# Recurrence and local attention: transfers moved to other points of a step, and DVE operations reordered

## The diff under test

In the recurrence, the load of v gets one more wait (for the first half-level of the inversion of tile `f`). The load of `a` moves behind the store of the output and waits for the residual products (`e`); the load of `r` waits in addition for the second state product (`z`), and the load of `g` goes last and waits for the first solve (`u`). On DVE, the first masking goes ahead of the small maximum `kmax`, the seeds go ahead of the second copy of `u`, and the second turn goes ahead of the second state sum. In local attention, the third and fourth quarters of q and k are loaded at steps 2 and 4 rather than ahead of step 0, the first four v tiles are loaded two by two around the first quarter, and POOL issues the second and third bias tables when steps 2 and 4 have been reduced.

```diff
--- before.py
+++ after.py
@@ -857,18 +857,25 @@
                         if b:
                             b.need("bv")
                             b.need("trans")
+                        if f:
+                            f.need("w", 1)
                         sp.dma_start(v_in[n.t % 2][:], p_view[2, :, :, tokens(n.t)]).then_inc(s_in_v[n.t % 2], 16)
                         load(n.t + 1, "sw", 4, ["scan"])
                         load(n.t + 1, "k", 1, ["kp"])
                         load(n.t + 1, "kkr", 6, ["at", "bt"])
-                        load(n.t + 1, "a", 5, ["am", "ap"])
                     if b:
                         b.need("yout")
                         b.did(sp.dma_start(y_view[:, :, tokens(b.t)], yv[b.t % 2][:]), "stored", 16)
-                    if f:
+                    if n:
+                        if f:
+                            f.need("e")
+                        load(n.t + 1, "a", 5, ["am", "ap"])
+                        if f:
+                            f.need("z", 1)
+                        load(n.t + 1, "r", 0, ["rt", "rk"])
+                    if f:
+                        f.need("u", 1)
                         load(f.t, "g", 3, ["yout"])
-                    if n:
-                        load(n.t + 1, "r", 0, ["rt", "rk"])
                     if f and f.t == TILES - 1:
                         for reader in ("at", "rt", "ap", "bt", "kt", "dec"):
                             f.need(reader)
@@ -1130,9 +1137,12 @@
                         key_gains(n, f)
                     if n:
                         n.need("ksum")
+                        if f:
+                            masked(f, 1)
                         n.did(dve.tensor_scalar(kss[:], PS[0:64, 6, 0:128], 1e-24, None, ALU.max), "kmax")
                     if f:
-                        masked(f, 1)
+                        if not n:
+                            masked(f, 1)
                         a_evict(f, 3)
                     if b:
                         m_next(b, 1)
@@ -1205,15 +1215,15 @@
                         a_evict(n, 1)
                         less_unit(n, f, 1)
                         a_evict(n, 2)
+                    if n:
+                        seeds(n, f)
                     if f:
                         half_u(f, 1)
                     if n:
-                        seeds(n, f)
                         turn_seed(n, 0)
+                        turn_seed(n, 1)
                     if f:
                         m_sum(f, 1)
-                    if n:
-                        turn_seed(n, 1)
 
                 run(dve, step)
 
@@ -2265,16 +2275,20 @@
         eng.wait_ge(s_scores, 4 * last + 4)
 
     def sync(sp, beside):
-        for b in range(4):
-            if b == 0:
-                for i in range(4):
-                    first, dil, rows = TILES[i]
-                    sp.dma_start(vt[i][0:rows, :], v_rows[first:first + rows, :]).then_inc(s_vt[i], 16)
+        def load_qk(b):
             for i in range(2):
                 sp.dma_start(qk[i][:, :, columns(b)],
                              qk_dram[i].rearrange("(j p) t -> p j t", p=128)[:, :, columns(b)]).then_inc(s_qk[b], 16)
+
+        for b in range(2):
+            for i in (2 * b, 2 * b + 1):
+                first, dil, rows = TILES[i]
+                sp.dma_start(vt[i][0:rows, :], v_rows[first:first + rows, :]).then_inc(s_vt[i], 16)
+            load_qk(b)
         loaded = 4
         for t in range(NS):
+            if t in (2, 4):
+                load_qk(1 + t // 2)
             while loaded < len(TILES) and loaded <= max(n for _, _, n in STEPS[min(t + 3, NS - 1)][5]):
                 first, dil, rows = TILES[loaded]
                 if loaded >= NV:
@@ -2291,6 +2305,8 @@
         pool.wait_ge(s_skew, 16 * NG)
         for g in range(NG):
             heads = slice(g * HEADS, (g + 1) * HEADS)
+            if g:
+                pool.wait_ge(s_reduced, 4 * (2 * g + 1))
             pool.dma_start(table[g][:], skewed[:, heads, 0:256]).then_inc(s_table[g], 16)
         for b in range(4):
             pool.wait_ge(s_qk[b], 32)
```

## The computation

```python
def step(S, inp):                       # first block: recurrence, 16 heads of 64
    r_t, w_t, k_t, v_t, kk_t, a_t = inp
    sa = jnp.einsum('bhvk,bhk->bhv', S, -kk_t)
    S = (S * w_t[:, :, None, :]
         + sa[..., None] * (kk_t * a_t)[:, :, None, :]
         + v_t[..., None] * k_t[:, :, None, :])
    y_t = jnp.einsum('bhvk,bhk->bhv', S, r_t)
    return S, y_t
...
for window, dilation in ((128, 1), (512, 4), (2048, 16)):     # second block: 8 heads of 64
    o_i, lse_i = dilated_window_attention(q, k, v, rel_bias, window, dilation)
...
mix = jax.nn.softmax(jnp.stack(lses, axis=0), axis=0)
o = jnp.einsum('gbsh,gbshd->bshd', mix, jnp.stack(outs, axis=0))
```

## The kernel as it stood

| what | value |
|---|---|
| median of three runs | 3130.23 us (3127.43 to 3136.4) |
| the profiled execution's own time | 3121.84 us |
| its span | 3120.1 us |
| mean granted clock of TensorE | 0.967 |
| PE busy | 2900.5 us (93%) |
| DVE busy | 1602.7 us (51%) |
| ACT busy | 1079.2 us (35%) |
| POOL busy | 620.0 us (20%) |
| DMA, mean rate over the span | 105 GB/s |

### Its profile

How to read it: one execution, slowest core, us unless ns; L and a number is a source line. 1 busy time by engine, 2 the same in 40 slices (tenths; PEclk the granted TensorE clock), 3 DMA queues, 4 the chain that set the end, 5 groups by cost and what they waited for, 6 DMA issues and landing times. The chain is left out here.

```text
span 3120.1 us, 78633 instructions
## 1 busy us (share of the span) xinstructions
PE 2900.5 (93%) x35058; PEld 2399.0 (77%) x35058; DVE 1602.7 (51%) x2628; ACT 1079.2 (35%) x2001; POOL 620.0 (20%) x417
## 2 busy tenths in 40 slices
PE   7999999999878888888889999999999998999899
PEld 4887888887467787887777778888777896777677
DVE  5533242433177777777664662122477204777762
ACT  4223332322635445455453441010222103556310
POOL 5522222210023233232321120000000001333320
PEclk8999999999979999999998999999999998999999
DMA  5123331211833232342316762011121226225472
GB/s 173 61 78 115 108 105 48 95 48 53 264 99 106 73 102 82 87 112 71 97 45 179 235 177 71 27 34 41 41 68 61 88 89 218 72 87 178 163 247 85
DMA packets 344272, 326.20 MB, mean 105 GB/s; under 512 B 14159, under 2 KB 258255, under 8 KB 343296
## 3 DMA queue, kind: packets, MB, share of 16 engines
q1 hardware_dynamic: 315344, 261.72, 27.5%
q10 hardware_dynamic: 24480, 47.21, 4.3%
q0 software_dynamic: 4112, 12.25, 1.5%
HBM read 203.18 MB, written 122.64 MB: 104 GB/s over the span
## 5 line engine op out<-in xcount | busy, mean ns | idle before, releaser
L331 PE MATMUL pj_ps<-pj_x_hi,pj_w_hi 128*128 128x512 f32 x1024 | 402.2, 393 | 11.0 <-DVE pj_w_lo L280 5.7
L331 PE MATMUL pj_ps<-pj_x_lo,pj_w_hi 128*128 128x512 f32 x1024 | 399.7, 390 | 0.0
L331 PE MATMUL pj_ps<-pj_x_hi,pj_w_lo 128*128 128x512 f32 x1024 | 399.6, 390 | 0.0
L1921 PE MATMUL dm_ps<-h_hi,dm_w_hi 128*128 128x512 f32 x896 | 279.8, 394 | 0.0
L1921 PE MATMUL dm_ps<-h_hi,dm_w_lo 128*128 128x512 f32 x896 | 276.2, 389 | 0.0
L1921 PE MATMUL dm_ps<-h_lo,dm_w_hi 128*128 128x512 f32 x896 | 276.1, 390 | 0.0
L221 POOL TENSOR_TENSOR pj_x<-h 128x512 f32<-128x512 f32 x128 | 166.8, 1304 | 484.8 <-DVE pj_x_lo L275 435.9
L275 DVE TENSOR_TENSOR pj_x_lo<-pj_x,pj_x_hi 128x512 fp32r<-128x512 f32 x128 | 92.1, 719 | 319.9 <-ACT pj_x_hi L350 319.7
L331 PEld LDWEIGHTS pj_ps<-pj_x_hi,pj_w_hi 128*128 128x128 f32 x1024 | 193.0, 188 | 55.2 <-DVE pj_w_lo L280 8.3
L331 PEld LDWEIGHTS pj_ps<-pj_x_lo,pj_w_hi 128*128 128x128 f32 x1024 | 192.8, 188 | 40.4 <-issue 1.0
L331 PEld LDWEIGHTS pj_ps<-pj_x_hi,pj_w_lo 128*128 128x128 f32 x1024 | 192.8, 188 | 40.1
(11 more groups left out here) (260 smaller groups left out, 6055.8 us busy)
## 6 DMA issues: line engine op xcount, KB each, us to landing
proj<-pj_out ACTq DMA_DIRECT2D x128, 256.0 KB, 2.5
pj_w<-w_in SPq DMA_DIRECT2D x32, 512.0 KB, 4.1
proj<-lr_out SPq DMA_DIRECT2D x32, 512.0 KB, 5.1
dm_w<-w_out SPq DMA_DIRECT2D x32, 512.0 KB, 5.3
dm_w<-w_in SPq DMA_DIRECT2D x32, 512.0 KB, 4.8
partial<-wa_ob SPq DMA_DIRECT2D x48, 264.0 KB, 2.2
mo_part<-partial SPq DMA_DIRECT2D x16, 792.0 KB, 8.7
wa_vt<-v_rows SPq DMA_DIRECT2D x44, 260.0 KB, 3.1
```

What stands on the lines that cost most here:

```text
L331: mm = pe.matmul(ps[i][:], wp, xp, start=k == 0 and m == 0, stop=k == KT - 1 and m == len(parts) - 1)
L1921: last = pe.matmul(PS[:, 2 * i + b, :], wp, hp[:, k, t0:t0 + 512], start=k == 0 and m == 0, stop=k == KT - 1 and m == len(parts) - 1)
```

## Forecast, written ahead of the run

PE, busy 93% of the span and running in order, was taken as the bound, its idle time as what could be saved. 12 + 14 + 3 = 29 us less gave 3101 us, range 3080 to 3121 us.

## Timing with the edit

Change in run time: -0.46%.

| | before | after |
|---|---|---|
| median of 20 runs each | 3135.31 us (3127.43 to 3147.61) | 3122.80 us (3108.49 to 3132.02) |
| ratio to before | | 0.9954, 95% interval 0.9944 to 0.9963 |
| profiled execution, span | 3120.1 us | 3130.4 us |
| recurrence, from the first masking's start to the last one's | 751.5 us | 765.2 us |
| local attention, from the first score reduction's start to the last one's | 314.1 us | 302.7 us |

What follows compares the result with a forecast made beforehand.

Steps and rivals of the forecast that it cites:

- The term for attention: Local attention: spreading quarters and tables takes perhaps 3 us of the 5.0 us idle ahead of the first loaded q and k products.
- a late fourth quarter: Local attention: the fourth quarter of q and k comes late for step 8, giving back some of the saving.
- The term for DVE's order: Recurrence, level 1: moving seeds and second turn earlier saves 12 of the 15.8 us PE waits for turned seeds.
- The step that the seeds fit into DVE's idle time: Recurrence: seeds of 0.76 us fit DVE's 1.37 us hole ahead of the second copy of u; turns about 0.7 us sooner.
- The term for issue idle: Recurrence: spreading transfers removes 60% of PE's 23.6 us idle for "issue" ahead of three groups, 14 us.
- its mechanism's second half: Recurrence: keeping kkr, y and a together and moving v, r and g away removes 60% of the issue idle, 14 us.
- The first half: Recurrence: PE's 23.6 us of issue idle ahead of three groups is instructions arriving late behind queued data.

## Review

### Why the forecast of 29 us came out at half

**Main cause.** The changed kernel took 0.9954 of the time before (0.9944 to 0.9963), 14.4 us less, where 29 us were forecast. The forecast expected 26 of the 29 us in the recurrence, from PE's idle time there; that idle time did not go but moved. With both parts of the recurrence changed and attention as before, the kernel measured 0.9963 (0.9950 to 0.9976), 11.6 us less, while PE's idle time in the recurrence rose from 107.6 to 121.2 us, the part of it marked "issue" (no recorded event explains it) from 39.8 to 57.5 us. The gain itself has two parts of like size. The first is local attention: with its part alone the kernel measured 0.9968 (0.9950 to 0.9986), 10.0 us less, and in the trace of the changed kernel two intervals of 10.34 and 8.09 us between ACT's copies at the start of attention are back at the usual 3.47 us, 11.5 us together. Before, SP issued all eight loads of q and k (8 MB) ahead of step 0, which took its queue 23.10 us, and POOL issued all three bias tables (3 MB) at the same time; PE waited there for the second quarter of q and k and for a tile of v. The second is the recurrence with its 11.6 us. On that same chip, another than attention's part was measured on, the whole change gave 0.9932 (0.9915 to 0.9950), 21.3 us, near the product of the two parts, 0.9931. So the gain is 14.4 us by the larger set of runs and 21.3 us by the smaller; both lie below the 29 us that were forecast, and which of the two parts is the larger is not settled.

**The term for attention was too small, and its idle time was of another kind.** The forecast took 3 us, from the one idle time of 5.0 us that stood ahead of the score products of the loaded q and k, as idle time of the same sort as in the recurrence, and set some of it against a late fourth quarter. It measured 10.0 us alone. The 5.0 us were a wait for data: PE's first weight load on the loaded q and k started 0.06 us after the second quarter's last transfer had landed, 24.5 us after the first score reduction had started. In the changed kernel, with two of the three bias tables and half of q and k issued later, that quarter landed 18.9 us after that start, 1.2 us before it was needed; no run parts the tables from the quarters. The forecast left out the second wait, 2.99 us for a tile of v queued behind the same loads, which landed 0.68 us after the last of them, and it left out that PE's work between the two waits is slow: from 2615 to 2630 us of the trace before, its mean granted clock was 0.77. The interval between the results on another engine (ACT's copies) holds all three; a single idle row holds one. The late quarter cost nothing: the two copies of the step that needs it follow at 4.29 and 4.33 us, as before the change (4.29 and 4.32 us).

**The term for DVE's order was too large.** The forecast took 12 of the 15.8 us for which PE waited for the turned seeds. The step that the seeds fit into DVE's idle time ahead of the second copy of u was right: in the changed kernel both turns run as one stretch of 1.30 us directly after that copy. But the state sum then ends last, and PE waits 9.6 us for it in place of the 15.8 us; the forecast had left 3.8 us for it. With the order on DVE alone the wait for the maskings fell too, from 30.4 to 25.1 us, while the wait for `mat_k`, which DVE makes next, rose from 3.1 to 10.1 us and the issue idle from 39.8 to 53.2 us. So 11.5 us less at two waits met 20.4 us more at the next ones, and PE's idle time there rose in all, from 107.6 to 118.1 us. What was left in the measured time was a ratio of 0.9981 (0.9967 to 0.9995), 6.0 us, and in the trace it stands beside a busy time of 631.5 us against 646.0 us, not beside less waiting.

**The term for issue idle failed in its mechanism's second half.** The forecast took PE's idle time for "issue" as instructions that arrive late behind queued data, and expected 60% of 23.6 us, 14 us, to go when the transfers are spread. The first half holds: in the trace before, all 15 single waits for "issue" longer than 1.2 us (29.0 us together) ended 1.2 to 1.8 us after a 16 KB block had landed on the instruction queue, and 14 of these 15 blocks had started with 14 or more data packets in flight (median over all 171 blocks: none). With the loads cut to one eighth of their bytes, so that the kernel computed on old data, 4 such waits were left, the issue idle in the recurrence fell from 39.8 to 19.2 us and the kernel took 46.6 us less. The second half fails: with the transfers alone moved, the issue idle rose to 49.8 us, and with the whole change to 68.6 and 55.1 us in two traces (23 waits over 1.2 us in the first of them). It moved with the transfers, most visibly to the output products early in a pass, where v now travels (0.2 us before, 17.2 us after). The transfers alone still made the kernel 7.8 us faster (0.9975, 0.9961 to 0.9989), but not by the forecast's way, so that this part of the sum came in by luck: PE's busy time in the recurrence fell from 646.0 to 627.7 us with its mean granted clock up from 0.92 to 0.95, which may be the way but is not shown to be. The gain seems to hang on the wait that parts v from g; without it the ratio was 0.9997 (0.9984 to 1.0011), and the two intervals just overlap.

The Trainium skill, page "Runtime: NRT & Kernel Launch", section "Instruction fetch mechanics", says that instructions are refilled in blocks of 16 KiB by DMA and that the cost of crossing a block is mostly hidden. The trace agrees on the block (277 packets and 4.54 MB on the instruction queue, 16.4 KB each). It agrees on the cost for most blocks and not for all: of the 171 blocks in the recurrence before, 15 were followed by a wait of PE longer than 1.2 us, 29.0 us together.

**What stays open.** Why fewer or better spread transfers raise PE's granted clock is not settled. Over the recurrence the clock record shows 28 and 27 falls to 0.50 in the two traces with an unchanged recurrence, 15 to 18 in the six with a reordered one, and 11 with the small loads, where PE also multiplied other data, which no run parts from the size of the loads. In single passes a fall to the lower level follows a stretch in which PE waited: from 1170 to 1172 us it was busy for 0.87 of 2 us, and from 1172 to 1174 us the granted clock was 0.50, 1.2 GHz. With the new order on DVE PE waited less there, busy for 1.28 to 1.46 us of each 2 us, and stayed at 1.00, 2.4 GHz. The Trainium skill, page "TensorE: Matmul & The Clock Gate", section "What's actually happening", says that the clock gate is set by how busy PE has been, and these rows agree. Another stretch does not fit so simply: with attention's part alone the profile has PE busy for all of the 10 us from 2600 to 2610 us, at a clock of 0.50 throughout. No run varied the waits alone, and the kernel with the transfers moved but v left in its place had the same 0.95 and gained nothing, so the clock by itself is not a full account. Nor do the traces show where in the recurrence its share of the gain lies: the stage lasted 751.5 and 745.5 us in two traces without a change to it, and 745.9 to 765.2 us in six with one. The difference between the two determinations of the whole change, 0.9954 and 0.9932, is also left open; their intervals share the stretch from 0.9944 to 0.9950.

### What to carry to other kernels

Read a stall at the start of a stage from the spacing of its results, not from one idle row: the two long intervals of 10.34 and 8.09 us told 11.5 us where the idle row told 5.0 us. Before taking idle time marked "issue" for late instructions, compare its end with the landing of the data that the kernel waits for there: in attention the two lay 0.06 us apart. Loads that are issued ahead of a stage as one block can hold back later transfers of that queue, as the 23.10 us of q and k here held back a tile of v; issue each a few steps ahead of its use. Before moving the transfers of a loop, measure their whole cost once with small loads (46.6 us here), and ask whether idle time that comes from queued transfers will follow them to their new place, as it did here (39.8 us before, 49.8 us with the transfers moved).

### What the runs showed of the hardware that was not expected

- In the recurrence before, all 15 of PE's waits for "issue" longer than 1.2 us ended 1.2 to 1.8 us after a 16 KB block of instructions had landed; 14 of these blocks had started with 14 or more data packets in flight, against a median of none over all 171.
- Idle time that the profile marks "issue" can be a wait for data: the 4.96 us ahead of the first products of the loaded q and k ended 0.06 us after those loads had landed.
- Cutting the loads of the recurrence, 3.5 MB for each pass of about 48 us, to one eighth took 51 us off its 751.5 us, although the DMA share there was only 0.30 before; with one eighth of the bytes the share was 0.09 and PE's busy time for the same products 614.23 us instead of 646.01 us.
- PE's granted clock fell to 0.50 after a wait that left it busy for 0.87 of 2 us, and it fell 28 times over the recurrence's 16 tiles in the kernel before; its mean over the recurrence was 0.92 there, 0.93 in the other trace with an unchanged recurrence, and 0.94 to 0.95 in every kernel with a reordered one.
- Busy and idle time of PE traded against each other in these traces: from the kernel before to the one with both parts of the recurrence, busy time fell from 646.0 to 632.0 us and idle time rose from 107.6 to 121.2 us, and the two traces' recurrences were equally long (753.5 and 753.0 us), though by the timed runs the kernel was 11.6 us faster.
